# Experts' rows gathered on TensorE by a token-by-slot matrix, in place of a row gather by DMA

**Trace summary.** The page is one execution under the profiler, slowest core; times in us unless marked ns, Lnnn a source line. Parts: engine busy times, 40 slices in busy tenths (PEclk is TensorE's granted clock), DMA queues, the critical chain, the costliest instruction groups (busy, mean ns, idle before and its releaser), DMA issues. The chain is left out here.

```text
span 2835.8 us, 38025 instructions
## 1 busy us (share of the span) xinstructions
PE 2333.8 (82%) x14986; PEld 1392.8 (49%) x14987; DVE 708.8 (25%) x1145; ACT 600.0 (21%) x956; POOL 492.3 (17%) x570
## 2 busy tenths in 40 slices
PE   6999988998899987699738777777777777777996
PEld 5777756766676665487512222222222222224875
DVE  3222211444344443232321001000000000014234
ACT  3156661223223323222200000000000000004132
POOL 2012215543354442000010000000000000001012
PEclk9999999999999999699869999998899899998998
DMA  6222222211111110142359999999999999995321
GB/s 237 95 63 72 67 45 61 61 43 39 34 41 41 41 41 3 70 183 75 120 184 396 393 395 398 397 393 399 399 394 394 393 397 397 398 403 194 98 88 60
DMA packets 224815, 567.11 MB, mean 200 GB/s; under 512 B 32312, under 2 KB 121272, under 8 KB 202200
## 3 DMA queue, kind: packets, MB, share of 16 engines
q1 hardware_dynamic: 213960, 515.11, 48.7%
q0 software_dynamic: 5616, 33.42, 4.0%
q10 hardware_dynamic: 5120, 16.78, 1.5%
HBM read 529.89 MB, written 35.39 MB: 199 GB/s over the span
## 5 line engine op out<-in xcount | busy, mean ns | idle before, releaser
L1785 PE MATMUL moe_ps<-moe_w_up,moe_x_T 128*64 128x512 f32 x2048 | 545.5, 684 | 176.0 <-DMA moe_w_up<-in_w_up 164.2
L1785 PEld LDWEIGHTS moe_ps<-moe_w_up,moe_x_T 128*64 128x64 f32 x2048 | 157.1, 154 | 540.7 <-issue 385.1
L1804 PE MATMUL moe_ps<-moe_w_down,moe_hid_T 128*64 128x512 f32 x1024 | 240.7, 619 | 21.2 <-DVE moe_hid_T L1843 16.5
L944 PE MATMUL mix_ps<-norm_high,mix_w_high 128*128 128x512 f32 x432 | 196.7, 455 | 11.6 <-POOL mix_w_low L1404 9.6
L1840 DVE TENSOR_TENSOR moe_hid<-moe_sig,moe_ps 128x256 f32<-128x256 f32 x32 | 13.5, 421 | 709.1 <-ACT moe_sig L1814 709.1
L1814 ACT ACTIVATE moe_sig<-moe_ps 128x256 f32<-128x256 f32 x32 | 12.3, 383 | 751.3 <-PE moe_ps L1785 751.3
L944 PE MATMUL mix_ps<-norm_low,mix_w_high 128*128 128x512 f32 x432 | 170.8, 395 | 0.0
L944 PE MATMUL mix_ps<-norm_high,mix_w_low 128*128 128x512 f32 x432 | 170.5, 395 | 0.0
L1759 POOL DMA_DIRECT2D moe_ids<-token_table x32 | 17.4, 543 | 826.0 <-PE moe_ps L1773 822.7
L1804 PEld LDWEIGHTS moe_ps<-moe_w_down,moe_hid_T 128*64 128x64 f32 x1024 | 71.4, 141 | 170.0 <-issue 126.1
L1404 POOL TENSOR_TENSOR mix_w_low<-mix_w_rkv,mix_w_high 128x512 fp32r<-128x512 f32 (+1 forms) x108 | 146.3, 1354 | 15.7 <-POOL mix_w_high L1402 0.2
(11 more groups left out here) (348 smaller groups left out, 3644.9 us busy)
## 6 DMA issues: line engine op xcount, KB each, us to landing
moe_w_up<-in_w_up SPq DMA_DIRECT2D x128, 2048.0 KB, 28.6
moe_w_down<-in_w_down SPq DMA_DIRECT2D x64, 2048.0 KB, 27.3
mix_w_rkv<-in_w_in SPq DMA_DIRECT2D x52, 512.0 KB, 3.8
attn_w_qk<-in_w_in SPq DMA_DIRECT2D x16, 1024.0 KB, 5.6
out_weights<-in_w_out SPq DMA_DIRECT2D x16, 1024.0 KB, 5.4
expert_rows<-moe_y ACTq DMA_DIRECT2D x64, 256.0 KB
gate_weights<-in_ple_gate SPq DMA_DIRECT2D x16, 1024.0 KB, 5.5
values_weights<-in_w_in SPq DMA_DIRECT2D x8, 1024.0 KB, 15.3
```

The source lines that it names most:

```text
L944: ins = pe.matmul(ps[:, bank, :], w[:, i // CUT % CUTS, k % CUT, :], x[:, k, :], start=(k == 0 and w is w_h and x is norm_h), stop=(k == K ...
L1785: ins = pe.matmul(ps[64 * c:64 * c + 64, 2, :].rearrange("p (a f) -> p a f", a=2), x_T[:, k, :], cols[:, :, c, :], start=(k == 0), stop=(k ...
L1804: ins = pe.matmul(ps[64 * c:64 * c + 64, 4 + b, :], hid_T[:, f % 2, f // 2, :], w_d[:, n, s, (2 * c + b) * BANK:(2 * c + b + 1) * BANK], s ...
```

**Timings so far.**

- median of 3 runs: 2837.43 us (2836.06 to 2840.09)
- profiled execution: its own time: 2837.46 us
- its span in the trace: 2835.8 us
- PE busy: 2333.8 us (82%)
- DVE, ACT, POOL busy: 708.8, 600.0, 492.3 us
- bytes moved by DMA: 567.11 MB
- up matmuls, L1785: 2048 records, 545.5 us busy
- down matmuls, L1804: 1024 records, 240.7 us busy

**Computes.**

```python
x = x + jnp.concatenate([sb, rw], axis=-1) @ w_out[i]
hn = rms_norm(x, ln2_g[i])
x = x + hier_moe(hn.reshape(B * S, D), router_g[i], router_g_b[i], router_e[i], router_e_b[i],
                 w_up[i], w_down[i]).reshape(B, S, D)
...
# hier_moe: h is (512, 2048), w_up (32, 2048, 1024), w_down (32, 512, 2048)
g_w, grp = lax.top_k(g_prob, 1)
e_w, e_idx = lax.top_k(jax.nn.softmax(e_sel, axis=-1), TOP_K_IN_GROUP)
...
def expert_block(args):
    xb, e = args
    gate, up = jnp.split(xb @ w_up[e], 2, axis=-1)
    return (jax.nn.silu(gate) * up) @ w_down[e]
```

**Change tried.** The normed rows are no longer stored, token numbers are no longer scattered, and no rows are gathered by DMA. The slot numbers (as floats) and the factor of each token's norm stay in SBUF. For each expert VectorE builds `take`, 128 tokens x 4 x 64 slots, which holds a token's norm factor where the token sits in the slot and 0 elsewhere. TensorE multiplies it with `x_rows`: 16 matmuls of 128x64 by 128x512, which give the 64 rows in two banks with columns split over the two halves of the partitions. ScalarE copies them out, and TensorE transposes eight 128x128 tiles. The gather for the next expert is placed in the turn before: one half ahead of the transposes of `hid`, one half after them, and the transposes of the rows after the first piece of the down weights. It is also done in the last turn, for an expert that doesn't exist. The transpose ahead of the router becomes a float32 matmul with a diagonal matrix. A second, smaller edit leaves out the zeroing of the token table. Here `x_rows` is passed to `experts` in place of `rows_dram` and `token_table`.

```diff
@@ -194,12 +193,12 @@
     TT, D = rows.shape[1], rows.shape[2]
     KT = D // P
     with Stage(nc, tag) as st:
-        normed = st.sb("normed", [P, TT, D]) if rows_dram is not None else None
-        diag = st.sb("diag", [P, TT, P]) if rows_dram is None else None
-        ss = st.sb("ss", [P, 3, TT])
+        diag = st.sb("diag", [P, TT, P])
+        ss = st.sb("ss", [P, 2, TT])
...
-            if rows_dram is not None:
-                for t in range(TT):
-                    sp.wait_ge(scaled, t + 1)
-                    sp.dma_start(rows_dram[t * P:(t + 1) * P, :], normed[:, t, :]).then_inc(stored, 16)
-                sp.wait_ge(stored, 16 * TT)
 
         @block.scalar
         def _(act):
...
             for t in range(TT):
-                source, target = (C["ident"][:], diag[:, t, :]) if normed is None else (rows[:, t, :], normed[:, t, :])
-                v.tensor_scalar(target, source, ss[:, 2, t:t + 1], None, ALU.mult).then_inc(scaled, 1)
+                v.tensor_scalar(diag[:, t, :], C["ident"][:], root[:, t:t + 1], None, ALU.mult).then_inc(scaled, 1)
             if g is not None:
                 v.wait_ge(gain_in, 16)
             for k in range(0, KT, 1 if out_low else 2):
...
                     bank = ps[:, k % 4, t * P:(t + 1) * P]
-                    if normed is None:
-                        ins = pe.matmul(bank, rows[:, t, k * P:(k + 1) * P], diag[:, t, :], start=True, stop=True)
-                    else:
-                        ins = pe.transpose(bank, normed[:, t, k * P:(k + 1) * P], C["ident"][:])
+                    ins = pe.matmul(bank, rows[:, t, k * P:(k + 1) * P], diag[:, t, :], start=True, stop=True)
...
         edges = st.sb("edges", [P, NB + 2])
         block_min = st.sb("block_min", [P, NB, E])
         own_index = st.sb("own_index", [P, 1])
-        token_id = st.sb("token_id", [P, NT, 16], I32)
         g4, g4b = st.sb("g4", [P, NT, G]), st.sb("g4b", [P, NT, G])
         pick = st.sb("pick", [P, NT, G, EG])
         e8, e8b, cand = (st.sb(n, [P, NT, EG]) for n in ("e8", "e8b", "cand"))
@@ -1518,7 +1504,7 @@
         reached = st.sb("reached", [P, NT, NB + 2])
         candidate = st.sb("candidate", [P, NT, NB + 1])
         c1, c2, c3, c4, c5 = (st.sb(n, [P, NT, 1]) for n in ("c1", "c2", "c3", "c4", "c5"))
-        slot_f = st.sb("slot_f", [P, 2, NT])
+        slot_f = R["slot_f"]
         count = st.sb("count", [P, E])
...
-            do.go(pool.iota(token_id[:], [[P, NT], [0, 16]], base=0, channel_multiplier=1))
             do(pool.memset(ones_row[:], 1.0))
             pool.nop().then_inc(sem["iota"], 1)
-            pool.wait_ge(sem["slots_ready"], 2)
-            for n in range(2):
-                for t in range(NT):
-                    pool.indirect_dma_start(
-                        out=token_table, out_offset=bass.IndirectOffsetOnAxis(ap=R["slot"][:, n, t:t + 1], axis=0),
-                        in_=token_id[:, t, :], in_offset=None).then_inc(sem["scattered"], 16)
-            pool.wait_ge(sem["scattered"], 16 * 2 * NT)
...
     with Stage(nc, "moe") as st:
         g = st.sb("gain", [P, KT])
-        ids = st.sb("ids", [SLOTS, 16], I32)
-        x_in = st.sb("x_in", [SLOTS, D])
+        NT = x_rows.shape[1]
+        slot_at = st.sb("slot_at", [P, SLOTS])
+        take = st.sb("take", [P, NT, SLOTS])
+        x_in = st.sb("x_in", [P, D // 2])
...
         @block.gpsimd
         def _(pool):
-            def turn(i, expert, row, first):
-                if not first:
-                    pool.wait_ge(sem["x_turned"], i * 2)
-                pool.dma_start(ids[:], token_table[ds(row, SLOTS), :]).then_inc(sem["ids_in"], 16)
-                wait_apart(pool, sem["ids_in"], (i + 1) * 16)
-                pool.indirect_dma_start(out=x_in[:], out_offset=None, in_=rows_dram,
-                                        in_offset=bass.IndirectOffsetOnAxis(ap=ids[:, 0:1], axis=0)
-                                        ).then_inc(sem["x_in"], 16)
-            turns(pool, turn)
+            pool.iota(slot_at[:], [[1, SLOTS]], base=0, channel_multiplier=0, allow_small_or_imprecise_dtypes=True
+                      ).then_inc(sem["slot_at"], 1)
 
         @block.tensor
         def _(pe):
+            def gather(i, b):
+
+                if b == 0:
+                    wait_apart(pe, sem["take"], i + 1)
+                for t in range(NT):
+                    for c in range(2):
+                        ins = pe.matmul(ps[64 * c:64 * c + 64, 6 + b, :], take[:, t, :],
+                                        x_rows[:, t, (2 * c + b) * BANK:(2 * c + b + 1) * BANK], start=(t == 0),
+                                        stop=(t == NT - 1))
+                ins.then_inc(sem["gathered"], 1)
+
+            def turn_x(i):
+
+                for b in range(2):
+                    wait_apart(pe, sem["x_in"], i * 2 + b + 1)
+                    for k in range(4):
+                        ins = pe.transpose(ps[:, b, k * P:(k + 1) * P], x_in[:, b * BANK + k * P:b * BANK + (k + 1) * P],
+                                           C["ident"][:])
+                    ins.then_inc(sem["x_turned"], 1)
+
             def turn(i, expert, row, first):
-                wait_apart(pe, sem["x_in"], (i + 1) * 16)
-                for b in range(2):
-                    for k in range(KT // 2):
-                        kk = b * KT // 2 + k
-                        ins = pe.transpose(ps[:, b, k * SLOTS:(k + 1) * SLOTS], x_in[:, kk * P:(kk + 1) * P],
-                                           C["ident"][0:SLOTS, 0:SLOTS])
-                    ins.then_inc(sem["x_turned"], 1)
+                if first:
+                    gather(0, 0)
+                    gather(0, 1)
+                    turn_x(0)
+                pe.wait_ge(sem["x_scaled"], i * 2 + 2)
 
                 for n in range(UP):
                     pe.wait_ge(up_in[n], (i + 1) * 16)
                     for s in range(4):
                         k = 4 * n + s
-                        if k % (KT // 2) == 0:
-                            pe.wait_ge(sem["x_scaled"], i * 2 + k // (KT // 2) + 1)
                         cols = w_u[:, n, s, :].rearrange("p (a c f) -> p a c f", a=2, c=2)
                         for c in range(2):
                             ins = pe.matmul(ps[64 * c:64 * c + 64, 2, :].rearrange("p (a f) -> p a f", a=2),
@@ -1787,10 +1776,12 @@
                             if c == 0 and k == KT - 1:
                                 ins.then_inc(sem["up_done"], 1)
                     ins.then_inc(sem["up_used"], 1)
+                gather(i + 1, 0)
                 pe.wait_ge(sem["hidden"], i + 1)
                 for c in range(2):
                     ins = pe.transpose(ps[:, 3, c * P:(c + 1) * P], hid[:, c * P:(c + 1) * P], C["ident"][:])
                 ins.then_inc(sem["hid_turned"], 1)
+                gather(i + 1, 1)
                 pe.wait_ge(sem["hid_kept"], i + 1)
                 if not first:
                     pe.wait_ge(sem["y_kept_v"], i)
@@ -1805,13 +1796,24 @@
                                                 w_d[:, n, s, (2 * c + b) * BANK:(2 * c + b + 1) * BANK],
                                                 start=(f == 0), stop=(f == FT - 1))
                     ins.then_inc(sem["down_used"], 1)
+                    if n == 0:
+                        turn_x(i + 1)
             turns(pe, turn)
 
         @block.scalar
         def _(act):
+            def keep_gathered(i):
+
+                for b in range(2):
+                    act.wait_ge(sem["gathered"], i * 2 + b + 1)
+                    act.activation(x_in[:, b * BANK:(b + 1) * BANK], ps[:, 6 + b, :], ACT.Copy).then_inc(sem["x_in"], 1)
+
             def turn(i, expert, row, first):
+                if first:
+                    keep_gathered(0)
                 act.wait_ge(sem["up_used"], (i + 1) * UP)
                 act.activation(sig[:], ps[:, 2, 0:F // 2], ACT.Sigmoid).then_inc(sem["sigmoid"], 1)
+                keep_gathered(i + 1)
                 act.wait_ge(sem["down_used"], (i + 1) * DOWN)
                 if not first:
                     act.wait_ge(sem["stored"], i * 32)
@@ -1828,20 +1830,50 @@
         @block.vector
         def _(v):
             v.wait_ge(sem["gain_in"], 16)
+            v.wait_ge(sem["slot_at"], 1)
+            own = R["slot_f"]
+
+            def keep_x(i, b):
+
+                v.wait_ge(sem["x_turned"], i * 2 + b + 1)
+                k = slice(b * 4, b * 4 + 4)
+                v.tensor_tensor(x_T[:].rearrange("p (c k) s -> p k c s", c=2)[:, k, :, :],
+                                ps[:, b, :].rearrange("p (k c s) -> p k c s", k=4, c=2),
+                                g[:].rearrange("p (c k) -> p k c", c=2)[:, k, :].unsqueeze(3
+                                                                             ).to_broadcast([P, 4, 2, SLOTS]),
+                                ALU.mult).then_inc(sem["x_scaled"], 1)
+
+            def choose(i, first):
+
+                if not first:
```

(78 more changed lines are left out.)

**Predicted.** The prediction took transfers to bound the expert turns, before and after. From 2837 us it took 68 us over 31 turns and 5 us at the start, and added 5 us at the tail: 2769 us, 8 times in 10 between 2742 and 2800.

**Effect.** Faster: a run takes 3.0% less time than it did.

The changed kernel takes 2754.08 us (median of 4 runs, 2749.39 to 2760.7) against 2838.76 us before on the same chips: ratio 0.9704, 95% interval 0.9682 to 0.9726, so 84.7 us less. Its profiled execution took 2754.92 us, with a span of 2753.2 us.

A forecast was written before the change was run, and what follows sets the result against it.

The forecast's parts named there:

- Transfers bind the turn, TensorE doesn't, before or after: Expert turns: transfers set 34.4 us a turn before and about 32.2 us after, against TensorE's 24.9 and 30.1 us.
- TensorE's need in the changed kernel: Expert turns: 24.9 us plus 7.1 us of added matmuls, less 1.9 us of filled gaps, so 30.1 us a turn.
- A turn of 32.2 us: Expert turns: with the gather's transfers gone, a turn falls from 34.4 to about 32.2 us; 31 turns give back 68 us.
- the engine share of the gather's queue: Expert turns: the gather's queue takes 6.2% of the 16 engines' time, 2.1 us a turn, leaving transfers 32.3 us.
- 33.0 us by bytes: Expert turns: the turn shrinks with the bytes moved, 34.4 x (13.31 - 0.53) / 13.31 = 33.0 us.
- 31.5 us if the gather also slowed the weights: Expert turns: perhaps 31.5 us a turn, if the scattered gather also slowed the weights' transfers.
- The start, 5 us gained: Before the first expert: scatter, number load and row gather go, but choosing, gathering, copying and transposing remain; 5 us gained.
- The transpose ahead of the router, put at no cost: Ahead of the router: the transpose grows from 9.54 to about 14 us but starts earlier, so it changes nothing.
- The tail, 5 us lost: Last turn: the useless gather costs about 5 us after the last up matmuls.
- The way to a slower kernel: Expert turns: TensorE at its average pace (17.0 + 7.5 us) becomes the bound, 34.6 us a turn, about 2848 us; slower: 0.04.

**Why the prediction was right, and which term was too small.**

The main cause of the 84.7 us is that no rows are brought to the experts by DMA any more. With those transfers alone left out of the kernel before, and nothing added on TensorE, the time was 2751.2 us against 2754.1 us for the whole change, and the median turn was 31.6 us in both, where it was 34.3 us.

- **Transfers bind the turn, TensorE doesn't, before or after: right, but for the first four turns.** The prediction put TensorE's need in the changed kernel at 30.1 us a turn. It was 29.2 us: the first four turns took that, with TensorE never idle. A later turn took 31.6 us, with about 2 us of waiting for weights (2.25 and 1.87 us in two neighbouring turns).
- **A turn of 32.2 us: the term that was mis-sized.** The prediction had 32.3 us by the engine share of the gather's queue, 33.0 us by bytes, and 31.5 us if the gather also slowed the weights. That last case is the one: 31.6 us. So 31 turns gave back 81.0 us between the first and the last sigmoid, and not 68 us, and the time came out 15 us under the 2769 us predicted, inside the range of 2742 to 2800 us.
- **Where a turn's cost lay.** The time of 31 turns, read from one execution of each variant of the kernel before, goes up in steps. From 970.2 us without transfers of rows it is 34.2 us to 1004.4 us with the same 64 rows of 8 KB brought every turn by a plain transfer onto 128 partitions, which is about what the bytes ask for. It is 38.5 us more with the rows on 64 partitions (1042.9 us), 4.1 us more with the indirect form (1047.0 us), and 5.6 us more with the load of token numbers (1052.6 us). The last two are of the size of the scatter, though the total times go the same way (2818.9 us, 2826.7 us, and 2836.3 us for the kernel before beside them). The share of the 16 DMA engines' time that is put down to one queue counts only that queue's own packets. With plain transfers of rows onto 64 partitions it was 4.7% of 300 us for about nine turns, 1.6 us a turn, where a turn grew by 2.3 us (1042.9 - 970.2 us over 31 turns). The rest stood in the other queues: the share of the experts' stores rose from 3.9 to 4.8%, and the weights took 92.6% for 111.24 MB against 94.3% for 115.05 MB with the rows on 128 partitions, 2.50 against 2.46 us for each MB.
- **The start, 5 us gained: not shown.** The first up matmul starts 5.8 us earlier, at 1473.2 us, but the kernel before with rows brought for the first expert alone, whose work up to there is that of the kernel before, also started it at 1473.0 us. Of the 5.8 us, 3.7 us are already there when the output projection starts (1196.6 against 1200.3 us for its first matmul), in stages that the change hardly touches. So the gain isn't clear of the scatter between executions, and that it came near 5 us is luck. The parts were off too. The transpose ahead of the router, put at no cost, took 17.14 us and not 14 us (9.54 us before) and cost about 3.5 us in spite of its earlier start: the first load of weights for the experts is issued only 0.2 us earlier than before (1406.19 against 1406.38 us). Without the scatter of token numbers the expert stage then issues its own first load 9.4 us earlier (1453.75 against 1463.18 us). And from the first load of the expert stage to the first up matmul it is 19.5 us in place of 15.9 us, as the first gather runs 9.81 us on a TensorE that had stood idle for 7.14 us, where a later one takes 7.25 us.
- **The tail, 5 us lost: right.** From the last sigmoid to the last copy of the stage it is 16.1 us in place of 10.6 us, with the useless gather in the last turn.
- **The way to a slower kernel didn't come about.** It took the average 17.0 us of a turn's up matmuls as TensorE's need. Its 34.6 us doesn't follow from its own terms either: 24.5 us for up and down, 7.5 us for the gather at the same pace, 3.9 us for the rest of a turn and 1.9 us of gaps taken off give 34.0 us, no slower than the 34.4 us that it started from. The up matmuls were that long since TensorE waited for weights and then ran at a lower clock: in the kernel before, 16 records took 3.65 us at a granted clock of 1.00, and after a wait of 2.72 us they took 5.35 us at 0.68 (from 1713.7 to 1719 us), between the levels of 1.2 and 2.4 GHz. In the changed kernel the piece after a wait of 2.25 us took 3.65 us at 1.00. The granted clock between 1600 and 1900 us rose from 0.91 to 0.99, and the up matmuls took 461.0 / 32 = 14.4 us a turn.

The two pieces of up matmuls of the kernel before, in its timeline:

```profile
1707.32 3.65 PE L1785 MATMUL moe_ps<-moe_w_up,moe_x_T 128*64 128x512 f32 x16 [0.27 <-DMA moe_w_up<-in_w_up]
...
1713.70 5.35 PE L1785 MATMUL moe_ps<-moe_w_up,moe_x_T 128*64 128x512 f32 x16 [2.72 <-DMA moe_w_up<-in_w_up]
```

**What to carry to other kernels.**

Where one stage is bound by transfers, price a transfer that is to go by how much the rate of all queues dips while it runs, beside its bytes and its own queue's share: here the bytes gave 34 us over 31 turns, the share 65 us (2.1 us a turn), and leaving it out 82 us. Ask of each such transfer how many partitions it lands on; by an estimate from 1042.9 - 1004.4 us, a version that lands the gathered rows on 128 partitions would win back up to about 38 us from the kernel before, but none with the right rows was run. And work on another engine is free only up to its slack in that stage, against the turn that is left once the transfer is gone: here 31.6 us less the 24.8 us of a turn in which TensorE never waited for weights, of which the gather took 4.4 (29.2 - 24.8 us).

**What the runs showed of the hardware.**

- A load of 0.52 MB onto 64 partitions, beside a stream of weights onto 128, cost 2.3 us (GpSimd's queue) to 2.9 us (ScalarE's queue: 1059.7 - 970.2 us over 31 turns), and onto 128 partitions 1.1 us. From GpSimd's queue onto 64 partitions, the total rate fell from about 414 to about 350 GB/s in one slice of 7.5 us a turn. The page "SBUF — State Buffer" of the Trainium skill, section "Door 1: The DMA port swizzle (why `[64,N]` ≈ `[32,N]`)", says that the bandwidth depends on how many of the 16 ports the partitions reach, and partitions 0 to 63 lie on the even ones. The loads onto 64 and onto 128 partitions agree with that; the runs don't show the ports themselves.
- In the changed kernel the experts' stores, which leave from partitions 0 to 63 and 64 to 127 in two transfers issued together, took 3.9% for 4.72 MB, 2.5 us for each MB, as the weights do. So half the partitions each, in opposite halves, cost nothing extra here; whether it is the two halves or the direction that spares them wasn't tried.
- The same load of rows was no cheaper from ScalarE's queue than from GpSimd's: 34.6 against 33.9 us a turn. The page "DMA: Bandwidth & Descriptors" of the Trainium skill, in "Rules for kernel authors", says that spreading transfers over the issuing engines doesn't help bandwidth, as they share the same 16 engines; the runs agree. Why the load was 0.7 us dearer from ScalarE's queue stays open; it was also issued at another point of the turn.
- The up matmuls of all 32 turns were busy for 545.5 us before, for 505.8 us with the rows' transfers left out, and for 461.0 us with 16 matmuls more a turn as well; the granted clock between 1600 and 1900 us was 0.91, 0.93 and 0.99. The same 2048 records so took less time, the less TensorE stood waiting.
